# Value products in alternating head order, and the last expert's rows placed by matmuls

**Profiler page.** How to read it: one execution, slowest core, us unless ns; L and a number is a source line. 1 busy time by engine, 2 the same in 40 slices (tenths; PEclk the granted TensorE clock), 3 DMA queues, 4 the chain that set the end, 5 groups by cost and what they waited for, 6 DMA issues and landing times.

```text
span 1610.7 us, 19953 instructions
## 1 busy us (share of the span) xinstructions
PE 1547.9 (96%) x7445; PEld 1285.5 (80%) x7446; DVE 1168.7 (73%) x894; ACT 984.7 (61%) x839; POOL 112.9 (7%) x77
## 2 busy tenths in 40 slices
PE   7999999999789999999999999999999999999994
PEld 7877888887667887888888888888888888888883
DVE  4765554446856887444445988888888888888886
ACT  4465433445565776444335777777777777777775
POOL 2600000000002200000001001001001001001000
PEclk9999999999899999999999999999999999999997
DMA  9824655554324999455655999999999999999992
GB/s 331 296 79 129 213 183 185 192 196 159 105 62 135 368 371 378 167 183 184 202 189 192 384 377 368 380 378 371 379 374 374 374 381 369 379 376 367 374 370 98
DMA packets 222055, 441.84 MB, mean 274 GB/s; under 512 B 10786, under 2 KB 10946, under 8 KB 222001
## 3 DMA queue, kind: packets, MB, share of 16 engines
q1 hardware_dynamic: 214752, 428.44, 74.2%
q0 software_dynamic: 7248, 12.64, 2.6%
HBM read 443.15 MB, written 10.53 MB: 282 GB/s over the span
## 4 chain that ended last, share of the span: by engine, by line
PE 92%; DVE 4%; ACT 2%; issue 1%; DMA 1%; POOL 0%; ACTq 0%; SPq 0%; POOLq 0%; DVEq 0%
PE ps L1183 28%; PE ps L1184 28%; PE ps L1187 28%; PE ps L1568 1%; PE ps L1361 1%; PE ps L1362 1%; PE ps L1363 1%; PE ps L1296 1%; PE ps L1316 1%; PE ps L1283 1%; PE ps L1265 1%; PE ps L1495 0%; DVE nrm L854 0%; DVE h L888 0%; DMA h<-in_x 0%
## 5 line engine op out<-in xcount | busy, mean ns | idle before, releaser
L828 DVE TENSOR_TENSOR w_lo<-raw,w_hi 128x2048 fp32r<-128x2048 f32 x406 | 940.2, 2325 | 292.6 <-ACT w_hi L533 292.6
L533 ACT ACTIVATE w_hi<-raw 128x2048 fp32r<-128x2048 f32 x406 | 777.3, 1916 | 289.6 <-PE ps L1187 275.8
L1183 PE MATMUL ps<-w_hi,act_hi 128*128 128x512 f32 x1376 | 543.3, 395 | 6.4 <-ACT y_sb L760 3.3
L1184 PE MATMUL ps<-w_hi,act_lo 128*128 128x512 f32 x1376 | 538.0, 391 | 0.0
L1187 PE MATMUL ps<-w_lo,act_hi 128*128 128x512 f32 x1376 | 368.5, 390 | 0.0
L1183 PEld LDWEIGHTS ps<-w_hi,act_hi 128*128 128x128 f32 x1376 | 259.3, 188 | 61.8 <-issue 5.8
L1187 PEld LDWEIGHTS ps<-w_lo,act_hi 128*128 128x128 f32 x1376 | 258.8, 188 | 54.5
L1184 PEld LDWEIGHTS ps<-w_hi,act_lo 128*128 128x128 f32 x1376 | 259.4, 189 | 52.3
L1183 PE MATMUL ps<-w_hi,hT_hi 128*128 128x512 f32 x616 | 242.3, 393 | 0.0
L1184 PE MATMUL ps<-w_hi,hT_lo 128*128 128x512 f32 x616 | 240.0, 390 | 0.0
L1187 PE MATMUL ps<-w_lo,hT_hi 128*128 128x512 f32 x616 | 164.9, 390 | 0.0
(11 more groups left out here) (172 smaller groups left out, 893.5 us busy)
## 6 DMA issues: line engine op xcount, KB each, us to landing
raw<-in_moe_w_gate SPq DMA_DIRECT2D x112, 1024.0 KB, 7.1
raw<-in_moe_w_up SPq DMA_DIRECT2D x112, 1024.0 KB, 7.1
raw<-in_moe_w_down SPq DMA_DIRECT2D x112, 1024.0 KB, 7.0
raw<-in_ffn_w_gate SPq DMA_DIRECT2D x14, 1024.0 KB, 5.0
raw<-in_ffn_w_up SPq DMA_DIRECT2D x14, 1024.0 KB, 5.0
raw<-in_ffn_w_down SPq DMA_DIRECT2D x14, 1024.0 KB, 4.9
raw<-in_na_w_qkv SPq DMA_DIRECT2D x12, 1024.0 KB, 13.9
raw<-in_gqa_w_qkv SPq DMA_DIRECT2D x6, 1024.0 KB, 4.9
```

Source lines behind the costliest of these rows:

```text
L533: act.activation(w_hi[:, n % SPLIT], raw[:, n % RAW], ACT.Copy).then_inc(hi_ready, 1)
L828: dve.tensor_tensor(w_lo[:, n % SPLIT], raw[:, n % RAW], w_hi[:, n % SPLIT].bitcast(F32), ALU.subtract).then_inc(lo_ready, 1)
L1183: pe.matmul(out, hi(b), wh, start=start and b == 0, stop=False)
L1184: pe.matmul(out, lo(b), wh, start=False, stop=False)
```

**Timings so far.**

| what | value |
|---|---|
| time, median of 3 runs | 1614.14 us (1612.35 to 1614.63) |
| profiled execution, its own time | 1612.46 us |
| span of that execution | 1610.7 us |
| TensorE matmul busy | 1547.9 us (96%) |
| VectorE busy | 1168.7 us (73%) |
| ScalarE busy | 984.7 us (61%) |
| GpSimd busy | 112.9 us (7%) |
| DMA | 441.84 MB, mean 274 GB/s |
| chain that ended last, by engine | PE 92%, DVE 4%, ACT 2% |
| chain, by line | L1183, L1184, L1187 (the split products) 28% each; L1296, L1283, L1265 1% each |

**Task.**

```python
def attention_core(q, k, v):                  # layer 0 adds a position bias and a mask to s
    s = jnp.einsum('bqkgd,bskd->bkgqs', q, k)
    p = jax.nn.softmax(s, axis=-1)
    return jnp.einsum('bkgqs,bskd->bqkgd', p, v)   # the value products; head width 64

def moe_swiglu(h, w_router, w_gate, w_up, w_down):
    ht = h.reshape(B * S, D)
    top_vals, top_idx = lax.top_k(ht @ w_router, TOP_K)
    gates = jax.nn.softmax(top_vals, axis=-1)
    gate_full = jnp.sum(jax.nn.one_hot(top_idx, N_EXPERTS) * gates[..., None], axis=1)
    y = jnp.zeros((B * S, D))
    for e in range(N_EXPERTS):
        y = y + gate_full[:, e:e + 1] * swiglu(ht, w_gate[e], w_up[e], w_down[e])
    return y

h = h + rmsnorm(a, norm_g[i, 1])               # a: attention's output
f = rmsnorm(h, norm_g[i, 2])
h = h + rmsnorm(swiglu_or_moe(f), norm_g[i, 3])
```

**Change tried.** In attention the value products keep their number and their operands, but the two output halves now alternate at every product: for each chunk of keys the even head, then the odd head. At the end, the last expert's rows are no longer stored to memory. Both choices of every token are loaded back from y_rows while the last job runs, with the slots of the second choice cleared to zero ahead of the first expert; GpSimd adds them. GpSimd also builds 0/1 matrices from the row numbers of the last expert's table, and TensorE multiplies y_sb by them in fp32 (eight products of 512 columns), so that each row comes out at its token in PSUM. VectorE adds that to the stored sum. In a narrow job ScalarE keeps the second half of y_sb ahead of the third weight split of the next job instead of behind it.

```diff
--- before.py
+++ after.py
@@ -167,6 +167,9 @@
         sil = sb("sil", [P, T, COLS], F32, ffn)
         hT_hi = sb("hT_hi", [P, 2, T, PK * P], F32R, ffn)
         hT_lo = sb("hT_lo", [P, 2, T, PK * P], F32R, ffn)
+        sums = ExitStack()
+        second_sum = sb("second_sum", [P, T, D], F32, sums)
+        sums.close()
         tok_hi = sb("tok_hi", [P, T, D], F32R, ffn)
         tok_lo = sb("tok_lo", [P, T, D], F32R, ffn)
         y_sb = sb("y_sb", [P, T, D], F32, ffn)
@@ -186,6 +189,7 @@
         table = sb("table", [P, E, T, 4], F32, ffn)
         from_row = sb("from_row", [P, E, T], I32, ffn)
         to_row = sb("to_row", [P, E, T], I32, ffn)
+        place = sb("place", [P, T, SEQ], F32, ffn)
         gate_now = sb("gate_now", [P, T], F32, ffn)
         logit = sb("logit", [P, T, E], F32, ffn)
         pair = sb("pair", [P, T, E, E], F32, ffn)
@@ -243,9 +247,9 @@
             sem("rows_known"))
         y_emptied = sem("y_emptied")
         gate_ready, y_kept, y_stored = sem("gate_ready"), sem("y_kept"), [sem("y_stored_0"), sem("y_stored_1")]
-        y_last_stored = [sem("y_last_stored_0"), sem("y_last_stored_1")]
-        y_first_in, y_second_in, y_summed = (
-            sem("y_first_in"), [sem("y_second_in_0"), sem("y_second_in_1")], sem("y_summed"))
+        sums_cleared, y_first_in, y_second_in, y_summed = (
+            sem("sums_cleared"), sem("y_first_in"), sem("y_second_in"), sem("y_summed"))
+        place_ready, stored_summed, y_placed = sem("place_ready"), sem("stored_summed"), sem("y_placed")
         out_stored = sem("out_stored")
 
         def rows_of(ap):
@@ -395,11 +399,7 @@
                 sp.wait_ge(y_stored[i], 16 * (E - 1))
             for t in range(T):
                 sp.dma_start(nrm[:, t, :], choices[:, t, 0, :]).then_inc(y_first_in, 16)
-            for i in range(T):
-                sp.wait_ge(y_last_stored[i], 16)
-                sp.wait_ge(x_rows_in[i], 16 * E)
-            for t in range(T):
-                sp.dma_start(x_rows[:, t, :], choices[:, t, 1, :]).then_inc(y_second_in[t], 16)
+                sp.dma_start(second_sum[:, t, :], choices[:, t, 1, :]).then_inc(y_second_in, 16)
             for t in range(T):
                 sp.wait_ge(h_ready, 4 * T - T + t + 1)
                 sp.dma_start(out[0, t * P:(t + 1) * P, :], h[:, t, :]).then_inc(out_stored, 16)
@@ -465,6 +465,11 @@
             pool.wait_ge(logits_ready, 1)
             pool.memset(x_rows[:], 0.0).then_inc(rows_cleared, 1)
             pool.memset(y_sb[:, 1, :], 0.0).then_inc(rows_cleared, 1)
+
+            pool.wait_ge(rows_cleared, 2)
+            choices = y_rows.rearrange("(t p k) d -> p t k d", p=P, k=TOP_K)
+            for t in range(T):
+                pool.dma_start(choices[:, t, 1, :], y_sb[:, 1, :]).then_inc(sums_cleared, 16)
 
             pool.wait_ge(slots_ready, 1)
             pool.wait_ge(table_blank, 16)
@@ -495,9 +500,9 @@
                 pool.indirect_dma_start(
                     out=y_rows, out_offset=bass.IndirectOffsetOnAxis(ap=to_row[:, j, t:t + 1], axis=0),
                     in_=y_sb[:, t, :], in_offset=None,
-                    bounds_check=SEQ * TOP_K - 1, oob_is_err=False
-                    ).then_inc(y_last_stored[t] if j == E - 1 else y_stored[t], 16)
-
+                    bounds_check=SEQ * TOP_K - 1, oob_is_err=False).then_inc(y_stored[t], 16)
+
+            pool.wait_ge(sums_cleared, 16 * T)
             fetch(0, 1)
             fetch(1, 0)
             pool.wait_ge(x2_turned, 2)
@@ -511,13 +516,22 @@
                 if j + 2 <= E:
                     pool.wait_ge(x_turned, 2 * (j + 2))
                     fetch(min(j + 2, E - 1), 0)
-                pool.wait_ge(y_kept, 2 * (j + 2))
-                for t in range(T):
-                    store(j, t)
+                if j + 1 < E:
+                    pool.wait_ge(y_kept, 2 * (j + 2))
+                    for t in range(T):
+                        store(j, t)
                 if j + 2 < E:
                     pool.wait_ge(x2_turned, 2 * (j + 2))
                     pool.wait_ge(x_rows_in[1], 16 * (j + 2))
                     fetch(j + 2, 1)
+            for i in range(T):
+                pool.tensor_scalar(place[:, i, :], cst[:, C_IOTA:C_IOTA + SEQ], table[:, E - 1, i, 0:1], None,
+                                   ALU.is_equal).then_inc(place_ready, 1)
+            pool.wait_ge(y_first_in, 16 * T)
+            pool.wait_ge(y_second_in, 16 * T)
+            for t in range(T):
+                pool.tensor_tensor(nrm[:, t, :], nrm[:, t, :], second_sum[:, t, :], ALU.add
+                                   ).then_inc(stored_summed, 1)
 
 
         @block.scalar
@@ -778,9 +792,9 @@
                 act.wait_ge(y_emptied, j + 1)
                 act.wait_ge(piece_used, j * FFN_PIECES + (J0 + FFN_PIECES - 1))
                 keep_y(j, 0, slice(0, COLS), slice(4, 5))
-                split_piece(J0 + 2, j + 1)
                 act.wait_ge(piece_used, j * FFN_PIECES + (J0 + FFN_PIECES))
                 keep_y(j, 0, slice(COLS, D), slice(5, 6))
+                split_piece(J0 + 2, j + 1)
 
             def wide_job(j):
                 split_at[0] = J0 + SPLIT
@@ -1159,11 +1173,13 @@
             keep_turned_rows(0)
             find_slots()
             all_jobs(dve, wide_job, narrow_job)
-            dve.wait_ge(y_first_in, 16 * T)
             dve.wait_ge(gain_in[1], 16 * 4)
             for t in range(T):
-                dve.wait_ge(y_second_in[t], 16)
-                dve.tensor_tensor(nrm[:, t, :], nrm[:, t, :], x_rows[:, t, :], ALU.add).then_inc(y_summed, 1)
+                dve.wait_ge(stored_summed, t + 1)
+                dve.wait_ge(y_placed, t + 1)
+                dve.tensor_tensor(nrm[:, t, :], nrm[:, t, :],
+                                  ps[:, 2 * t:2 * t + 2, :].rearrange("p b n -> p (b n)"), ALU.add
+                                  ).then_inc(y_summed, 1)
                 dve.wait_ge(y_summed, t + 1)
                 dve.tensor_tensor(x_rows[:, t, :], nrm[:, t, :], gain[:, 1, :], ALU.mult).then_inc(scaled_ready, 1)
                 mean_square(7, t)
@@ -1289,13 +1305,13 @@
                         pe.wait_ge(s["pT_ready"], w + 1)
                         if w >= 1:
                             pe.wait_ge(s["o_split"], w)
-                        for q in range(4):
-                            par, b = q // 2, q % 2
-                            head = 4 * (w // 2) + 2 * b + par
+                        for b in range(2):
                             for c in range(2):
-                                last = pe.matmul(ps[par * HD:(par + 1) * HD, 6, b * P:(b + 1) * P],
-                                                 value(c, head), pT[:, w % 2, 2 * q + c, :],
-                                                 start=(c == 0), stop=(c == 1))
+                                for par in range(2):
+                                    head = 4 * (w // 2) + 2 * b + par
+                                    last = pe.matmul(ps[par * HD:(par + 1) * HD, 6, b * P:(b + 1) * P],
+                                                     value(c, head), pT[:, w % 2, 2 * (2 * par + b) + c, :],
+                                                     start=(c == 0), stop=(c == 1))
                         last.then_inc(s["o_ready"], 1)
 
             def down_blocks(n, s, half, buf, t, bank, job=None):
@@ -1575,6 +1591,15 @@
             keep_awake(5, 2, *tokens_hi)
             pe.wait_ge(wide_ready, 1)
             all_jobs(pe, wide_job, narrow_job)
+            pe.wait_ge(place_ready, T)
+            pe.wait_ge(x_ready, 2 * (E + 1))
+            pe.wait_ge(y_kept, 2 * (E + 1))
+            for t in range(T):
+                for half in range(2):
+                    for i in range(T):
+                        last = pe.matmul(ps[:, 2 * t + half, :], place[:, i, t * P:(t + 1) * P],
+                                         y_sb[:, i, half * COLS:(half + 1) * COLS], start=(i == 0), stop=(i == T - 1))
+                last.then_inc(y_placed, 1)
 
 
 # ---- launch: one core; inputs and outputs as the reference has them ----
```

**Forecast.** The prediction saw the change act in both layers' attention and at the kernel's end, where nothing overlaps with the work that sets the time: 1614.1 - 5.6 - 2.5 = 1606.0 us, 8 times in 10 between 1602.0 and 1610.5.

**After the run.** The edit saved 0.54% of the run time.

The changed kernel takes 1604.24 us (median of 5 runs, 1602.77 to 1606.39) against 1612.94 us for the kernel before (5 runs, 1610.83 to 1614.63). The ratio is 0.9946, 95% interval 0.9934 to 0.9958: 8.7 us faster. The profiled execution of the changed kernel has a span of 1600.5 us, 10.2 us less than the 1610.7 us of before.

A forecast was written before the change was run, and what follows sets the result against it.

The forecast's parts named there:

- 5.6 from the end: Kernel's end: placing the last expert's rows by TensorE, instead of storing and reloading them, was to gain 5.6 us.
- 2.5 from attention: Attention of both layers: 16 value blocks falling from 1.51 to about 1.0 us, 2.5 us counted of 8 after softmax waits.
- The half clock that would have doubled it: Kernel's end: TensorE drops to half clock while waiting for y_sb, so that placement takes 14 us.
- the second must wait for its placement and gains only about 5.6 us: Kernel's end: the second sum would follow the first by 2.6 us, but waits for its tile, placed at about 1595.8.
- not 6.6: Kernel's end: the first sum was to start 6.6 us earlier, its token tile being placed at about 1592.3.
- the way to a slower kernel: Products without overlap, half-clock placement, GpSimd's adds delaying VectorE's splits: about 1618 us; slower by over 0.2% had chance 0.05.

**Why the prediction was right, and where not.**

The forecast was 8.1 us less, 5.6 from the end and 2.5 from attention, and 1606.0 us; measured were 8.7 us less and 1604.24 us. The main cause of the gain is twofold, in about equal parts as far as the intervals tell. Value products that alternate between the two output halves overlap: a block of eight falls from 1.51 to 1.03 us, and with that alone the kernel gained 4.4 us (ratio 0.9973, interval 0.9963 to 0.9984). And the last expert's rows no longer go through memory: with that alone it gained 4.4 us as well (ratio 0.9973, interval 0.9962 to 0.9984).

**The overlap of the value products.** The forecast took it from the score products, which already alternated halves of the array (halves of its input rows, where the value products alternate output halves) and took 1.14 us for twice the columns with half as many products. It expected about 1.0 us a block, and it was 1.03. That the halves are the cause was shown by a kernel whose consecutive products went to other columns of the same half: 1.51 us, no gain. The single records show what overlaps: in the changed kernel two value records start 6 to 7 ns apart, one for each half, and the next two 0.109 us later; without alternation single ones follow each other at 0.109 us. The score products start in pairs 7 ns apart as well, so the analogy held. The Trainium skill, "TensorE: Matmul & The Clock Gate", "Part 3: Packing small matmuls — row/col tiling", says that small matmuls in different parts of the array run concurrently, with starts about 4 ns apart. The trace agrees, with 6 to 7 ns. The block fell by a third and not by half because the old order had a part of the overlap: where it went over from the even to the odd heads, once a block, eight of its sixteen records start within 0.385 us. Twelve steps of 0.109 us became eight.

**What of it reaches the end.** The step that was mis-sized: 16 blocks save 16 x 0.48 = 7.7 us, and the forecast counted 2.5 us on the path because TensorE waits for the softmax in some units; the run with the new order alone measured 4.4. In the traces the time from the first scores to the experts fell by 4.8 us in the changed kernel, by 3.7 with the new order alone, and by nothing with the new end alone (441.5 us, as before). Layer 0's attention, where TensorE has weight products to do beside it, is 2.0 us shorter up to its last value block (53.02 to 51.06 us), layer 1's 1.9 us (33.87 to 31.93), and layer 0's last block gives its 0.5 us.

The rest goes with TensorE's clock. The stretch between the two attentions, where nothing was changed, was shorter by another 0.9 us in every kernel with the new order (296.0 to 296.1 us against 297.5). There TensorE ran at half clock for a while in the kernel before, and in the one with the new end alone, and at full clock in the same work in the three with the new order. The stretch before (nine records, granted clock 0.50), then after (fifteen, 1.00); the columns are the stretch, its length, busy us and records of TensorE, its weight loads, VectorE, ScalarE and GpSimd, the granted clock, DMA share and GB/s:

```profile
385.35:388.70 3.35, 3.35 (x9) 2.60 (x9) 3.28 (x4) 2.46 (x3) 0.00 (x0) 0.50 0.00 0
```

```profile
381.40:384.80 3.40, 3.38 (x15) 2.81 (x16) 3.33 (x4) 2.74 (x3) 0.00 (x0) 1.00 0.00 0
```

TensorE had been busy for about 3.1 of the 5 us before it in both kernels, so these rows don't tell why the clock fell in one alone. The first scores of layer 1 gave 0.5 us in the changed kernel (9.54 to 9.02 us) and took 0.4 us more in the two others with the new order (9.90 and 9.91). Against that, the stretch from layer 1's last value block to the experts is 1.0 us longer: its granted clock fell from 0.96 to 0.89, and twelve products whose results nobody uses took 5.47 instead of 3.01 us. TensorE is busy for less of layer 1's attention than before (26.09 of 31.93 us, against 28.34 of 33.87) and is granted a lower clock in it (0.87 against 0.91). That the first brings about the second was not tested. So about 1 us of what attention gained, either way, is where the half clock happened to fall, which the forecast had no term for.

**The end.** The placement was sized rightly: 0.43 us a record of 512 columns was forecast at 0.43 to 0.5, and the eight products took 7.10 us. The half clock that would have doubled it did not come; the stretch with the placement had a granted clock of 1.00 throughout. The step that failed is "the second must wait for its placement and gains only about 5.6 us": the sums waited for something else, and neither of them for its placement. VectorE still had three weight splits in front of them, for the pieces of a ninth job that doesn't exist (the loop's body prepares the next job every time, and the last time too). The forecast took GpSimd's adds for harmless since they would be done before the placement. They were over before the first tile was placed (at 1583.65, against about 1585.8), but they ran from 1576.87 on beside those splits, and the three splits took 9.71 us. With the adds left out, and the stored sums with them, they took 2.29 us each again, and the first sum followed the last weight products by 5.83 us instead of 7.74. So, counted from the start of the last group of weight products, the first sum came 4.8 us earlier than in the kernel before (7.74 against 12.52 us) and not 6.6. The second sum came 15.10 us behind that group before (1601.53 - 1586.43), 10.30 us in the changed kernel (1590.48 - 1580.18) and 9.15 us without the adds (1593.48 - 1584.33): 4.8 us earlier with them, 5.95 without, which is close to the forecast of 5.6 (the forecast's own times, 1601.5 and 1595.8, give 5.7). One part of the change was not run by itself: in the changed kernel ScalarE scales the second half of the outputs ahead of the third split, so that this starts 1.1 us behind the start of the last weight products (1581.29 - 1580.18) instead of 2.9 (1589.36 - 1586.43), and its half of the third split starts 1.7 us behind it instead of 1.1. How the end's gain divides between this and the placement stays open.

Slowing VectorE's splits stood in the forecast only as a part of the way to a slower kernel. Beside the adds the first split took 3.14 us and the second 4.44; the third, when the adds were over, took 2.28. The two adds took 2.41 and 4.41 us. The Trainium skill, "SBUF — State Buffer", section "Who interferes with whom", says that a VectorE instruction with both inputs in SBUF contends with a GpSimd instruction that reads SBUF. Splits and adds are such a pair, and the trace agrees. By that page of the Trainium skill the one that comes second also waits for the whole of the other's instruction, instead of sharing with it. The first add ended 0.99 us into the first split (1579.28), the second 2.29 us into the second (1583.65). As an estimate from these rows, waiting gives 2.29 + 0.99 = 3.28 and 2.29 + 2.29 = 4.58 us, 0.14 more than was measured for each. An equal sharing would have about doubled the first split, since adds ran through the whole of it.

**A loss that nobody forecast.** Ahead of the last update of h there is a pause of 1.6 us in every kernel with the placement (1.60, 1.56 and 1.57 us in the chain or the timeline) and in none without it. It costs 0.8 us net (12.58 against 11.75 us from the first sum to the end). The traces point at the loading of VectorE's instructions. Just ahead of the pause, at 1594.42, a packet of 8 KB starts in the queue that the profile calls "instruction", and the update starts 1.79 us behind it (1.77 in the two other kernels with the placement). The kernel before has such a packet in the same place, at 1605.47, too. There VectorE had the update already, and only its closing instruction, behind the update, starts 1.77 us after the packet, when nothing waits for it (1.76 and 1.92 us in the two other kernels without the placement). This packet in the DMA view of 1594.40 to 1594.44 of the changed kernel, and of 1605.40 to 1605.50 of the kernel before:

```profile
q14 instruction: 1, 0.01, 65.3%
```

```profile
q14 instruction: 1, 0.01, 32.0%
```

VectorE's program has one more wait ahead of its sums in the changed kernel (five instead of four), which could put the update just behind such a load. No run moved that point by itself, so this cause is argued and not shown.

The two misses have opposite signs, 1.9 us more from attention and about 1.2 us less from the end, and nearly cancel. That the total came so close is luck in that measure; the two mechanisms are not.

**What to carry to other kernels.**

When small products leave half of the array's output rows idle, issue them so that neighbours go to different halves, down to the single product, and compare the distance between starts, not the durations. Before a wait is shortened, look at what the engine that ends it still has in its queue: a loop that prepares one job too many is free while the tail waits for memory and sets the end once it doesn't. Work given to an idle GpSimd is only free if VectorE isn't reading two SBUF tiles for something near the critical path at that time.

**What the runs showed of the hardware.**

- Eight fp32 products of 128 columns and 64 output rows took 1.03 us when neighbours went to different output halves, 1.51 us when they didn't, also with each in other PSUM columns than the one before. Alternated records started in pairs 6 to 7 ns apart, the pairs 0.109 us apart; unalternated ones singly, 0.109 us apart.
- VectorE's subtraction of two 128x2048 SBUF tiles took 2.29 us alone, and 3.14 and 4.44 us beside a GpSimd add of two 128x1024 SBUF tiles: each time 0.14 us less than 2.29 us plus what was left of the add when the subtraction started (0.99 and 2.29 us).
- At the end of every kernel, VectorE's next instruction behind those it already had started 1.76 to 1.79 us after the start of an 8 KB packet of the instruction queue (1.92 us in the kernel with its value products in other columns of the same half).
- With a shorter attention the half-clock stretches of TensorE lay elsewhere: the second layer's attention and the stretch behind it took 33.87 + 47.66 us before, 31.93 + 48.69 after and 33.52 + 47.20 with the value products alone changed, so that single stretches differ by 1.6 us where their sum differs by 0.1.
